# A two-layer decoder step on one core: ten homes for value pages, key loads between the last query panels' loads, and the w_uk absorption with the tokens stationary

## The chip, the cores and the metric

The kernel runs on one core of one Trainium2 chip. The metric is the device time of one execution in microseconds. "The kernel before" is the version ahead of the change, "after" the one with it.

## The reference, cut to what matters

A decoder step of two layers (an even one with sliding-window attention and a spatial gate, an odd one with a short convolution and latent attention, MLA), each between two feed-forward blocks. 512 prompt tokens and 8 sequences of 4 new tokens (32 sample tokens) pass together, 544 tokens. The change lies in the odd layer. There each head's query part `q_nope` is multiplied into the 256-wide latent space, and the sample tokens then attend over 16 cached pages of 128 tokens per sequence:

```python
ckv = rms_norm(c_kv, kv_norm)
q_abs = jnp.einsum('bshn,chn->bshc', q_nope, w_uk)          # absorption
...
past_ckv = pool_ckv[page_table].reshape(bd, past, c)         # 8 sequences x 16 pages
past_kpe = pool_kpe[page_table].reshape(bd, past, ROPE_DIM)
kc = jnp.concatenate([past_ckv, ckv], axis=1)
sc = mla_scores(q_abs, q_pe, kc, kp)                         # (q_abs . kc + q_pe . kp) * scale
p = jax.nn.softmax(sc, axis=-1)
o_lat = jnp.einsum('bhqj,bjc->bqhc', p.astype(kc.dtype), kc)
o = jnp.einsum('bshc,chv->bshv', o_lat, w_uv)
```

For the prompt tokens the kernel multiplies the latents into per-head keys and values instead, and attends in four blocks of 128.

## The kernel before, in words

All weights go through TensorE in "panels": SyncE loads a panel into `raw`, ScalarE rounds it into an upper half `w_hi`, VectorE writes the remainder `w_lo`, and TensorE makes three products for each tile (`panel`, L555 to L575). There are two slots for each buffer, so the load of panel n waits until `w_lo` of panel n-2 is done. Each engine's queue is written out by hand and is worked through in order; semaphores join them.

The odd layer (`odd()` of each engine) has 21 panels `odd_in`, eight panels `w_uq` (one for each query head, six tiles each), then the attention, then eight panels `odd_out`, of which SyncE loads the first two ahead of the attention. While `w_uq` runs, VectorE writes `qf` for each head (`q_done`) and, after head 2, the normalised latents `ckv` (`ckv_done`, L1671).

Between the last `w_uq` panel and the attention loop TensorE does: `nope_keys` (the prompt's keys, L777; ScalarE copies them to `kf`, `kf_done`), `mla_score(0)` (the scores of prompt head 0, L801), `absorb` (L828 to L842: for each of eight heads five products with `w_uk_t` stationary and the 32 sample tokens moving; VectorE copies the results to `qa` and `qa_new`, `qa_done`), `mla_values_of(j)` (the prompt's values, L788; ScalarE copies them, `vm_done`), `turn_new`, `score_new`, `turn_new_probs` and `new_values` (the attention of the sample tokens among themselves, L848 to L874).

The loop `attend()` has eight turns, h = 0 to 7. Turn h takes prompt head h (`mla_turn` transposes, `mla_score(h+1)`, `mla_values(h)`) together with one "row" of the sample attention: `score_row(h)` (L889) scores 4 pages of 4 sequences, `turn_row(h-1)` and `value_row(h-1)` (L904, L916) multiply the row before with its values. Two groups of four sequences with four rows each make eight rows. After turn 7 come the last `turn_row`, one piece of the output panels (`out_begin(0)`), and the last `value_row`.

Pages come by the page table. Key group u (0 to 31; four pages, 576 KB, one sequence's part of a row) is loaded by SyncE in `load_keys` into one of six slots; a slot is free when group u-6 has been scored. Value group u (four pages, 512 KB; four groups make a row) is loaded by GpSimd in `load_vals` into one of eight slots (`V_SLOTS`); slot u % 8 is free when group u-8 has been multiplied (`valued`). Slots 4 to 7 lie in the space of prompt heads 0 to 3 (`qk`), so groups 4 to 7 wait for `mla_scored` of those heads. Before the four DMAs of a group its queue reads four page numbers into registers (`page_numbers`, L452).

## Time and profile before

| | us |
|---|---|
| median of 3 runs | 2236.66 |
| lowest and highest run | 2235.36, 2239.82 |
| the profiled execution: its time | 2237.81 |
| the profiled execution: its span in the trace | 2236.2 |

The times of the trace's rows are microseconds from the start of the span. TensorE is busy 97% of the span, VectorE 46%, ScalarE 32%, GpSimd 12%; its mean granted clock is 0.979 of full speed. The attention stage of the odd layer lies between about 1605 and 1782.

### The profile page before, as it was taken

What the parts mean: (1) busy time and instruction counts of PE and PEld (TensorE: products, weight loads), DVE (VectorE), ACT (ScalarE), POOL (GpSimd) and SP (SyncE); (2) the same over time, 40 slices, a digit from 0 to 9 for tenths busy, and PEclk for the clock granted to TensorE, in tenths of its full rate; (3) what the DMA queues carried; (4) which work ended last, traced back from release to release, by engine and by line L of the source; (5) the groups of instructions that cost most, each with busy time, mean ns of one, the idle gap of its engine ahead of it and who ended that gap; (6) DMA issues with size and microseconds to landing.
All of it is one profiled execution on the core that took longest, in us unless ns stands there. A gap on an engine that the chain in (4) does not pass through costs nothing.

```text
span 2236.2 us, 41468 instructions
## 1 busy us (share of the span) xinstructions
PE 2161.2 (97%) x16686; PEld 2066.0 (92%) x16686; DVE 1032.4 (46%) x1299; ACT 707.4 (32%) x910; POOL 275.4 (12%) x285
## 2 busy tenths in 40 slices
PE   7999999999899999999999999999997899999997
PEld 7999999997799999999999999999843599999997
DVE  5442444555564424446443344656733364433444
ACT  5531222323444412223441222222333234412221
POOL 1001001300130000013000000404125330000003
PEclk9999999996899999999999999999989999999999
DMA  3234223221032222222222222222359522222221
GB/s 128 85 103 129 85 84 100 89 103 33 20 107 93 99 80 82 87 100 69 87 101 85 77 92 97 84 94 81 121 168 286 171 86 86 100 87 76 92 97 66
DMA packets 68854, 218.63 MB, mean 98 GB/s; under 512 B 10669, under 2 KB 23021, under 8 KB 68688
## 3 DMA queue, kind: packets, MB, share of 16 engines
q1 hardware_dynamic: 59440, 192.70, 26.2%
q0 software_dynamic: 9328, 24.75, 4.2%
q8 instruction: 58, 0.95, 0.2%
q14 instruction: 28, 0.23, 0.0%
HBM read 212.65 MB, written 5.78 MB: 98 GB/s over the span
## 4 chain that ended last, share of the span: by engine, by line
PE 89%; DVE 3%; issue 2%; DMA 2%; ACT 2%; SPq 1%; POOLq 1%; POOL 0%; DVEq 0%; ACTq 0%
PE ps L570 83%; DMA raw<-down 1%; DVE rinv L1282 1%; DVE w_lo L1272 1%; POOLq L452 1%; PE ps L889 1%; ACT prob L1090 1%; SPq L466 1%; PE ps L659 0%; PE ps L788 0%; PE ps L658 0%; DMA vals<-pool_v 0%; DMA keys<-pool_kt 0%; PE ps L685 0%; SPq L452 0%
## 5 line engine op out<-in xcount | busy, mean ns | idle before, releaser
L570 PE MATMUL ps<-hx_hi,w_hi 128*128 128x272 f32 x3376 | 702.5, 289 | 16.9 <-DVE hx_lo L1293 13.6
L1023 ACT ACTIVATE w_hi<-raw 128x1024 fp32r<-128x1024 f32 (+2 forms) x299 | 335.9, 1124 | 1183.7 <-PE ps L570 1162.3
L570 PE MATMUL ps<-hx_hi,w_lo 128*128 128x272 f32 x3376 | 699.5, 289 | 0.0
L570 PE MATMUL ps<-hx_lo,w_hi 128*128 128x272 f32 x3376 | 696.8, 288 | 0.0
L570 PEld LDWEIGHTS ps<-hx_hi,w_hi 128*128 128x128 f32 x3376 | 531.7, 188 | 20.8 <-issue 14.5
L570 PEld LDWEIGHTS ps<-hx_lo,w_hi 128*128 128x128 f32 x3376 | 531.2, 189 | 0.0
L570 PEld LDWEIGHTS ps<-hx_hi,w_lo 128*128 128x128 f32 x3376 | 527.8, 189 | 0.0
L1272 DVE TENSOR_TENSOR w_lo<-raw,w_hi 128x1024 fp32r<-128x1024 f32 (+2 forms) x299 | 423.1, 1415 | 118.7 <-ACT w_hi L1023 118.5
L570 PE MATMUL ps<-hid_hi,w_hi 128*128 128x272 f32 x1408 | 291.5, 288 | 4.5 <-DVE w_lo L1272 4.5
L570 PE MATMUL ps<-hid_lo,w_hi 128*128 128x272 f32 x1408 | 291.4, 288 | 0.0
L570 PE MATMUL ps<-hid_hi,w_lo 128*128 128x272 f32 x1408 | 291.4, 288 | 0.0
L570 PEld LDWEIGHTS ps<-hid_hi,w_hi 128*128 128x128 f32 x1408 | 220.2, 188 | 4.7 <-issue 4.7
L570 PEld LDWEIGHTS ps<-hid_hi,w_lo 128*128 128x128 f32 x1408 | 220.3, 188 | 0.0
L570 PEld LDWEIGHTS ps<-hid_lo,w_hi 128*128 128x128 f32 x1408 | 220.2, 188 | 0.0
L1300 DVE SCALAR_TENSOR_TENSOR x<-ps,x 128x544 f32 (+1 forms) x80 | 57.9, 724 | 305.1 <-PE ps L570 305.1
L1317 DVE TENSOR_TENSOR up<-ps,rinv 128x544 f32<-128x544 f32 x88 | 63.7, 724 | 291.5 <-PE ps L570 291.5
L1314 DVE TENSOR_TENSOR gate<-ps,rinv 128x544 f32<-128x544 f32 x88 | 63.7, 724 | 232.8 <-PE ps L570 231.9
L1735 POOL TENSOR_TENSOR sumsq<-x 128x544 f32<-128x544 f32 x7 | 7.6, 1091 | 1271.9 <-DVE x L1300 1267.8
L1740 POOL TENSOR_TENSOR sumsq<-sumsq,square 128x544 f32<-128x544 f32 x49 | 113.6, 2319 | 3.9
L486 POOL DMA_DIRECT2D vals<-pool_v x128 | 69.2, 541 | 111.4 <-issue 99.7
L1293 DVE SCALAR_TENSOR_TENSOR hx_lo<-x,gains,hx_hi 128x544 fp32r<-128x544 f32 (+1 forms) x48 | 78.9, 1648 | 0.1
L1054 ACT ACTIVATE hid_hi<-prod 128x544 f32 (+1 forms) x88 | 58.1, 660 | 48.2 <-DVE prod L1320 47.2
(279 smaller groups left out, 1583.1 us busy)
## 6 DMA issues: line engine op xcount, KB each, us to landing
raw<-gu SPq DMA_DIRECT2D x176, 512.0 KB, 3.2
raw<-down SPq DMA_DIRECT2D x64, 704.0 KB, 4.0
keys<-pool_kt SPq DMA_DIRECT2D x128, 144.0 KB, 4.4
vals<-pool_v POOLq DMA_DIRECT2D x128, 128.0 KB, 4.5
raw<-odd_in SPq DMA_DIRECT2D x21, 512.0 KB, 3.2
raw<-even_in SPq DMA_DIRECT2D x14, 512.0 KB, 3.2
raw<-even_out SPq DMA_DIRECT2D x8, 512.0 KB, 3.2
raw<-odd_out SPq DMA_DIRECT2D x8, 512.0 KB, 3.4
```

What stands on the lines that cost most here:

```text
L452: return nc.values_load_multi_w_load_instructions(table[0:1, at:at + 4], engines=(eng.engine,), min_val=0, max_val=N_POOL - 1)[1]
L466: eng.dma_start(keys[u % K_SLOTS][:, i], d["pool_kt"][bass.ds(page, 1)].rearrange("a p j c -> (a p) j c"))\
L486: eng.dma_start(vals[u % V_SLOTS][:, b], d["pool_v"][bass.ds(page, 1)].rearrange("a p c -> (a p) c"))\
L570: last = pe.matmul(acc[slot][0:m, a, 0:TH], w, r[:, t, a * TH:(a + 1) * TH], start=(begin and t == tiles[0] and one == 0), stop=((end if s ...
L1023: act.activation(w_hi[slot][:, 0:cols], raw[slot][:, 0:cols], ACT.Copy).then_inc(w_hi_done, 1)
L1054: act.activation(tile_of(hid_hi, i), prod[:], ACT.Copy).then_inc(hid_hi_done, 1)
L1272: dve.tensor_tensor(w_lo[slot][:, 0:cols], raw[slot][:, 0:cols], w_hi[slot][:, 0:cols].bitcast(F32), ALU.subtract).then_inc(w_lo_done, 1)
L1293: dve.scalar_tensor_tensor(out=tile_of(hx_lo, m), in0=tile_of(x, m), scalar=gains[:, norm, bass.ds(m, 1)], in1=tile_of(hx_hi, m).bitcast(F ...
L1300: dve.scalar_tensor_tensor(out=xm, in0=acc_of(slot), scalar=factor, in1=xm, op0=ALU.mult, op1=ALU.add)\
L1314: dve.tensor_tensor(halves(gate[:]), acc_of(n0 % 2), halves(rinv[:]), ALU.mult).then_inc(acc_read, 1)
L1317: dve.tensor_tensor(halves(up[:]), acc_of((n0 + 1) % 2), halves(rinv[:]), ALU.mult).then_inc(acc_read, 1)
L1740: pool.tensor_tensor(sumsq[:], sumsq[:], square[:], ALU.add).then_inc(sumsq_step, 1)
```

## The change

Value pages: there are now 12 slots, of which ten are in use at any time ("homes"). `VAL_HOME` gives group u the home u % 10; from group 20 on homes 0 and 1 are replaced by 10 and 11. Homes 0 and 1 lie in the part of `mix_hi` and `mix_lo` that prompt heads 4 to 7 fill later, 2 to 5 in space that is free otherwise, 6 to 11 in the space of heads 0 to 5, with a wait for those heads' scores. GpSimd loads value groups 0 and 1 at the start of the odd layer; group 2 waits for the last query head.

Key pages: SyncE loads key groups 0, 1 and 2 between the loads of the last `w_uq` panels; group 0 waits for the latents (`ckv_done`), group 2 for the convolution state's store.

Absorption: `absorb` now has one product for each head, with the head's 32 sample tokens stationary and the 256 latents moving, written to four groups of 32 rows in two banks. It stands between the second and third `nope_keys`. VectorE copies the result to `qt`, and `absorb_turn` transposes it with ten transposes after `mla_score(0)`. All four `mla_values_of` now follow it, ahead of `turn_new` and `score_new`; `turn_new_probs` and `new_values` move into turn 0 of `attend()`. Their banks in PSUM change accordingly, as do ScalarE's and VectorE's orders.

```diff
-V_SLOTS = 8
-HEAD_SLOTS = 4
+V_SLOTS = 12
+HEAD_SLOTS = 6
...
+        VAL_HOME = []
+        for u in range(GROUPS * PAGES):
+            home = u % 10
+            if home < 2 and u >= 2 * 10:
+                home += 10
+            VAL_HOME.append(home)
+
+        def uses_before(u):
+
+            return VAL_HOME[:u].count(VAL_HOME[u])
...
             if u == 0:
                 eng.wait_ge(table_landed, 16)
+                eng.wait_ge(ckv_done, KT)
+            if u == 2:
+                eng.wait_ge(stored_conv, 32)
+            if u == 3:
                 eng.wait_ge(q_done, HEADS)
-                eng.wait_ge(stored_conv, 32)
             if u == 4:
                 eng.wait_ge(qa_done, 1)
             if u >= K_SLOTS:
@@ -468,23 +488,26 @@
 
         def load_vals(eng, u):
 
+            home = VAL_HOME[u]
             if u == 0:
                 eng.wait_ge(table_landed, 16)
+                eng.wait_ge(panel_done, S_ODD)
+            if u == 2:
                 eng.wait_ge(q_done, HEADS)
-            if u == 1:
+            if u == 3:
                 eng.wait_ge(w_lo_done, ODD_OUT + 2)
-            if u == 3:
+            if u == 5:
                 eng.wait_ge(kf_ready, HEADS // 2)
-            if 4 <= u < 4 + HEAD_SLOTS:
+            if uses_before(u) == 0 and home >= 6:
                 eng.wait_ge(qa_done, 1)
-                eng.wait_ge(mla_scored, BLOCKS * (u - 3))
-            if u >= V_SLOTS:
-                before = u - V_SLOTS
+                eng.wait_ge(mla_scored, BLOCKS * (home - 5))
+            if uses_before(u):
+                before = max(v for v in range(u) if VAL_HOME[v] == home)
                 for b in range(GB):
                     eng.wait_ge(valued[b], GROUPS + before + 1)
             for b, page in enumerate(page_numbers(eng, DB * PAGES + 4 * u)):
-                eng.dma_start(vals[u % V_SLOTS][:, b], d["pool_v"][bass.ds(page, 1)].rearrange("a p c -> (a p) c"))\
-                   .then_inc(vals_landed[u % V_SLOTS], 16)
+                eng.dma_start(vals[home][:, b], d["pool_v"][bass.ds(page, 1)].rearrange("a p c -> (a p) c"))\
+                   .then_inc(vals_landed[home], 16)
...
-            load_matrix(ODD_UQ, d["w_uq"])
+            load_matrix(ODD_UQ, d["w_uq"], 0, 6)
+            load_keys(sp, 0)
+            load_matrix(ODD_UQ, d["w_uq"], 6, 7)
+            load_keys(sp, 1)
+            load_matrix(ODD_UQ, d["w_uq"], 7)
+            load_keys(sp, 2)
             load_matrix(ODD_OUT, d["odd_out"], 0, 2)
 
-            for u in range(GROUPS * ROWS * GB):
+            for u in range(3, GROUPS * ROWS * GB):
...
                 if 3 * h + k:
                     pe.wait_ge(mla_copied, 3 * h + k)
+                else:
+                    pe.wait_ge(qa_done, 1)
...
             def absorb():
 
-                pe.wait_ge(kf_done, HEADS + 1)
                 pe.wait_ge(q_done, HEADS)
                 for h in range(HEADS):
-                    q_h = qf[0:NOPE, h, SEQ:T]
+                    q = NS * (h % 4)
+                    pe.matmul(ps[q:q + NS, 6 + h // 4, 0:KV_LORA], qf[0:NOPE, h, SEQ:T], w_uk_t[:, h, :], start=True, stop=True)\
+                      .then_inc(absorbed, 1)
+
+            def absorb_turn():
+
+                pe.wait_ge(absorb_copied, 2)
+                for g in range(2):
                     for j in range(2):
-                        pe.matmul(ps[0:QK, 4, (j * HEADS + h) * NS:(j * HEADS + h + 1) * NS], w_uk_t[:, h, j * QK:(j + 1) * QK], q_h,
-                                  start=True, stop=True)
-                    pe.matmul(ps[0:NOPE, 5, h * NS:(h + 1) * NS], w_uk_t[:, h, 2 * QK:KV_LORA], q_h, start=True, stop=True)
+                        pe.transpose(ps[0:QK, 3, (2 * j + g) * P:(2 * j + g + 1) * P], qt[:, g, j * QK:(j + 1) * QK], ident[:])
+                    pe.transpose(ps[0:NOPE, 6, g * P:(g + 1) * P], qt[:, g, 2 * QK:KV_LORA], ident[:])
                     for c in range(KT):
-                        last = pe.matmul(ps[:, 6, (c * HEADS + h) * NS:(c * HEADS + h + 1) * NS], w_uk_t[:, h, c * P:(c + 1) * P], q_h,
-                                         start=True, stop=True)
+                        last = pe.transpose(ps[:, 7, (2 * c + g) * P:(2 * c + g + 1) * P], qt[:, g, c * P:(c + 1) * P], ident[:])
                 last.then_inc(qa_ready, 1)
...
+                    if h == 0:
+                        turn_new_probs()
                     if h + 1 < HEADS:
                         mla_score(h + 1, 1)
                     mla_turn(h, 2)
+                    if h == 0:
+                        new_values()
...
+                absorb()
                 nope_keys(2)
                 nope_keys(3)
                 mla_score(0)
-                absorb()
-                mla_values_of(0)
+                absorb_turn()
+                for j in range(BLOCKS):
+                    mla_values_of(j)
                 turn_new()
                 score_new()
-                mla_values_of(1)
-                mla_values_of(2)
-                turn_new_probs()
-                mla_values_of(3)
-                new_values()
...
+                dve.wait_ge(absorbed, HEADS)
+                dve.wait_ge(acc_read, ODD_OUT)
+                for g in range(2):
+                    dve.tensor_copy(qt[:, g, :], ps[:, 6 + g, 0:KV_LORA]).then_inc(absorb_copied, 1)
                 mla_maxima(0)
                 dve.wait_ge(qa_ready, 1)
...
+            load_vals(pool, 0)
+            load_vals(pool, 1)
...
-            for u in range(GROUPS * PAGES):
+            for u in range(2, GROUPS * PAGES):
                 load_vals(pool, u)
```

The instruction order, in three places. The first is SyncE's queue, where the last panels of `w_uq` and the first of `odd_out` are loaded. Before:

```order
L500 DMA raw_54<-w_uq 128x768 [waits w_lo_done]
L500 DMA raw_55<-w_uq 128x768 [waits w_lo_done]
L500 DMA raw_54<-w_uq 128x768 [waits w_lo_done]
L500 DMA raw_55<-odd_out 128x1024 [waits w_lo_done]
L500 DMA raw_54<-odd_out 128x1024 [waits w_lo_done]
L452 TENSOR_LOAD table [waits stored_conv,q_done,table_landed]
```

After, from the load of the sixth `w_uq` panel over the first key group to the next panel load:

```order
L523 DMA raw_54<-w_uq 128x768 [waits w_lo_done]
L469 TENSOR_LOAD table [waits ckv_done,table_landed]
L469 ISA x8
L486 ISA
L486 DMA keys_152<-pool_kt 96x384
L486 ISA
L486 DMA keys_152<-pool_kt 96x384
L486 ISA
L486 DMA keys_152<-pool_kt 96x384
L486 ISA
L486 DMA keys_152<-pool_kt 96x384
L523 DMA raw_55<-w_uq 128x768 [waits w_lo_done]
```

Eight instructions of reading registers and four DMAs (`keys<-pool_kt`) now stand between two panel loads, and the first register load waits for `ckv_done`.

The second is TensorE's queue behind the last query panel. Before, from the last two `nope_keys` (`w_uk`) over the scores of head 0 (`qk` alone) to the first head of the absorption (`w_uk_t`), which repeats for eight heads:

```order
L777 MATMUL ps<-ckv,w_uk 128x512 [waits kf_done]
L777 MATMUL ps<-ckv,w_uk 128x512
L801 MATMUL ps<-qk 128x512 [waits q_done,kf_done]
L801 MATMUL ps<-qk 128x384
L801 MATMUL ps<-qk 128x256
L801 MATMUL ps<-qk 128x128
L836 MATMUL ps<-qk,w_uk_t 96x32 [waits q_done,kf_done]
L836 MATMUL ps<-qk,w_uk_t 96x32
L838 MATMUL ps<-qk,w_uk_t 64x32
L840 MATMUL ps<-qk,w_uk_t 128x32 x2
```

After, from the first two `nope_keys` to the first transpose of the absorbed queries (`qt`):

```order
L805 MATMUL ps<-ckv,w_uk 128x512 x3
L862 MATMUL ps<-w_uk_t,qk 32x256 [waits q_done]
L862 MATMUL ps<-w_uk_t,qk 32x256 x7
L805 MATMUL ps<-ckv,w_uk 128x512 [waits kf_done]
L805 MATMUL ps<-ckv,w_uk 128x512
L805 MATMUL ps<-ckv,w_uk 128x512 [waits kf_done]
L805 MATMUL ps<-ckv,w_uk 128x512
L828 MATMUL ps<-qk 128x512 [waits q_done,kf_done]
L828 MATMUL ps<-qk 128x384
L828 MATMUL ps<-qk 128x256
L828 MATMUL ps<-qk 128x128
L870 MATMUL ps<-ident,qt 96x128 [waits absorb_copied]
```

The absorption moved ahead of the last two `nope_keys` and waits for `q_done`; what is left behind the scores are transposes that wait for VectorE's copies.

The third is GpSimd's queue at the start of the odd layer, behind the loads of `w_uk_t`, `cos` and `sin`. Before:

```order
L1813 DMA w_uk_t<-w_uk_t 64x2048 [waits panel_done]
L1813 DMA cos<-cos 128x544
L1813 DMA sin<-sin 128x544
L1735 TENSOR_TENSOR sumsq<-silu 128x544 [waits acc_read]
L1735 TENSOR_TENSOR square<-prod 128x544 [waits square_done,sumsq_step,acc_read]
L1740 TENSOR_TENSOR sumsq<-sumsq,square 128x544 [waits square_done]
```

After:

```order
L1852 DMA w_uk_t<-w_uk_t 64x2048 [waits panel_done]
L1852 DMA cos<-cos 128x544
L1852 DMA sin<-sin 128x544
L469 TENSOR_LOAD table [waits panel_done,table_landed]
L469 ISA x8
L509 ISA
L509 DMA vals_155<-pool_v 128x256
L509 ISA
L509 DMA vals_155<-pool_v 128x256
```

The first two value groups stand ahead of the squares of c_q; only the beginning of the first is shown.

## Rows read from the trace of the kernel before

**Rows 1.** The page's chain that ended last, by line.

```profile
PE ps L570 83%; DMA raw<-down 1%; DVE rinv L1282 1%; DVE w_lo L1272 1%; POOLq L452 1%; PE ps L889 1%; ACT prob L1090 1%; SPq L466 1%; PE ps L659 0%; PE ps L788 0%; PE ps L658 0%; DMA vals<-pool_v 0%; DMA keys<-pool_kt 0%; PE ps L685 0%; SPq L452 0%
```

**Rows 2.** TensorE's waits, 1640 to 1780: total us, times, longest.

```profile
PE ps L916 <- DMA vals<-pool_v: 11.5, 5, 3.6
...
PE ps L889 <- DMA keys<-pool_kt: 6.0, 6, 2.7
```

**Rows 3.** Windows, loads: length, busy by engine, PEclk, DMA share, GB/s.

```profile
1640.00:1650.00 10.00, 10.00 (x67) 4.45 (x66) 4.75 (x21) 5.25 (x15) 1.17 (x3) 1.00 0.01 3
1650.00:1675.00 25.00, 19.59 (x130) 9.71 (x132) 13.31 (x54) 11.29 (x32) 5.45 (x10) 1.00 0.66 203
1671.90:1748.00 76.10, 59.55 (x408) 26.92 (x408) 30.74 (x122) 25.69 (x76) 41.97 (x78) 0.93 1.03 280
1748.00:1773.20 25.20, 19.07 (x138) 10.09 (x138) 2.77 (x7) 4.31 (x9) 12.10 (x23) 0.86 0.52 151
```

**Rows 4.** GpSimd's timeline: start, us, instruction; value groups 3, 5, 7, 10, 31.

```profile
1622.80 2.29 POOL L486 DMA_DIRECT2D vals<-pool_v  x4 [1.36 <-issue]
...
1648.73 2.30 POOL L486 DMA_DIRECT2D vals<-pool_v  x4 [14.16 <-issue]
...
1671.90 2.30 POOL L486 DMA_DIRECT2D vals<-pool_v  x4 [11.66 <-issue]
...
1683.60 2.29 POOL L486 DMA_DIRECT2D vals<-pool_v  x4 [1.50 <-issue]
...
1768.96 2.29 POOL L486 DMA_DIRECT2D vals<-pool_v  x4 [1.81 <-issue]
```

**Rows 5.** TensorE's timeline: new_values, mla_turn, first key row, last value matmuls.

```profile
1642.43 1.06 PE L874 MATMUL ps<-ckv_new,p_st 32*32 32x256 f32 x16
...
1643.43 0.66 PE L811 MATMUL ps<-ident,p_mla 128*128 128x128 f32 x4
...
1646.88 1.50 PE L889 MATMUL ps<-keys,qa 96*32 96x512 f32 x12
...
1773.21 0.64 PE L916 MATMUL ps<-vals,p_st 128*32 128x256 f32 x8 [2.82 <-DMA vals<-pool_v]
```

**Rows 6.** Windows ahead of the attention loop, columns as in rows 3.

```profile
1616.09:1628.19 12.10, 12.10 (x82) 11.25 (x81) 2.17 (x10) 0.00 (x0) 5.55 (x11) 0.71 1.01 276
1628.19:1635.43 7.24, 7.24 (x55) 4.19 (x54) 2.02 (x6) 3.55 (x8) 2.15 (x4) 0.74 0.40 119
1635.43:1643.43 8.00, 8.00 (x33) 3.31 (x31) 2.11 (x11) 3.35 (x13) 0.00 (x0) 0.82 0.38 121
```

**Rows 7.** TensorE's timeline: start of the sixth query panel, and nope_keys.

```profile
1591.78 0.52 PE L570 MATMUL ps<-cq_hi,w_hi 128*128 128x272 f32 x2
...
1605.41 7.03 PE L777 MATMUL ps<-ckv,w_uk 128*128 128x512 f32 x16
```

**Rows 8.** Timeline, 1586 to 1597: SyncE, VectorE and ScalarE.

```profile
1587.00 5.08 SPq L500 DMA_DIRECT2D raw<-w_uq  x2
...
1587.75 1.48 DVE L1671 SCALAR_TENSOR_TENSOR ckv<-ckv,kv_gain,up 128x544 f32<-128x544 f32 x2
...
1591.90 0.85 ACT L1023 ACTIVATE w_hi<-raw 128x768 fp32r<-128x768 f32 x1 [4.35 <-PE ps L570]
...
1594.00 0.96 DVE L1272 TENSOR_TENSOR w_lo<-raw,w_hi 128x768 fp32r<-128x768 f32 x1
```

**Rows 9.** SyncE's timeline: the DMAs of key groups 9 and 10.

```profile
1661.70 1.82 SPq L466 DMA_DIRECT2D keys<-pool_kt  x4
1665.08 1.82 SPq L466 DMA_DIRECT2D keys<-pool_kt  x4
```

**Rows 10.** DMA issues of the page, and raw's time to landing, 1545 to 1610.

```profile
keys<-pool_kt SPq DMA_DIRECT2D x128, 144.0 KB, 4.4
...
vals<-pool_v POOLq DMA_DIRECT2D x128, 128.0 KB, 4.5
...
DMA to landing us min/median/max: 2.8/3.1/3.9
```

More of the change, by code:

```diff
@@ L855, in score_new @@
                         q, bb = NS * b, g * GB + b
-                        new = ps[q:q + NS, 5, g * NS:(g + 1) * NS]
+                        new = ps[q:q + NS, 7, g * NS:(g + 1) * NS]
                         for k in range(KT):
@@ L897, in turn_row @@
                 if r == 0:
-                    pe.wait_ge(vm_done, BLOCKS)
+                    pe.wait_ge(new_copied, 1)
                 else:
@@ L1228, in odd @@
                            .then_inc(mla_copied, 1)
+                        if h == 0 and c == 1:
+                            act.wait_ge(new_turned, 2)
+                            act.wait_ge(w_lo_done, ODD_OUT + 2)
+                            act.activation(p_st2[:].rearrange("p g r -> p (g r)"), ps[0:NS, 7, 0:GROUPS * P], ACT.Copy).then_inc(new_copied, 1)
                     if h + 1 < HEADS:
```

61 lines of the change are left out of this document (31 added, 30 removed).

## The prediction

> **What bounds the kernel now.** The chain of waits first: TensorE's panels (L570) hold most of the span, and behind them stand the register loads of the page tables on GpSimd's and SyncE's queues (L452, L466) [rows 1]. The reader is to see that a loop made of instruction issue is on the path. The table of waits puts it in the attention stage: five waits of TensorE for values, 11.5 us, six for keys, 6.0 us [rows 2]. The windows then show three phases. No transfer runs from 1640 to 1650, 203 GB/s to 1675, a full 280 GB/s (share 1.03) to 1748, and half of that until the last value lands [rows 3]. GpSimd's queue explains the ends: value group 3 is issued at 1622.80, group 5 at 1648.73, group 7 at 1671.90, since groups 4 to 7 go into head slots that are free only once heads 0 to 3 are scored; from group 7 on nothing holds it and it issues without pause to group 31 at 1768.96 [rows 4]. These are 24 intervals in 97.06 us, 4.04 each; undisturbed a group takes 1.50 + 2.29 = 3.79 us. TensorE's last value matmuls wait 2.82 us for that last group and start at 1773.21 [rows 5]. So the end of the stage is set by when this unbroken stream starts and by how many groups it has to issue.
>
> **Ahead of the stage.** Absorption runs from 1616.09 to 1628.19 at a granted clock of 0.71; the two stretches behind it run at 0.74 and 0.82 [rows 6]. From the last panel's end (1605.41) to the first key row (1646.88) it is 41.47 us [rows 5, 7].
>
> **Absorption.** Removed: 12.10 us. Added: 8 products of 256 columns, that is 16 instructions; the same shape and column groups, in `new_values`, takes 1.06 us for 16 [rows 5]. Bounds: 1.06, and four times that, 4.2, if the four 32-row groups did not run side by side; I take 1.06, since only the contraction depth differs. Ten transposes: four cost 0.66, ten 1.65 [rows 5]. Two VectorE copies of 256 columns lie while TensorE does the last two key products (`nope_keys`); if this cover went they would cost under 1 us. Net -9.4 us. The product now stands ahead of two `nope_keys` and waits for the last query head; I give it 0.3. The kf copies on ScalarE start as much later.
>
> **The value products of the prompt** move together and no longer stand between `score_new` and the first `mla_turn`. So what they covered is bare: 11 VectorE instructions, 2.11 us busy [rows 6] (mask, maxima, normalisation), with two hand-overs 2.4 us. The small new-token transposes and products only move into head 0; their wait for ScalarE's copy is covered by head 0's scores. Sum at the old clock: 41.47 - 9.4 + 0.3 + 2.4 = 34.8. At full clock the two stretches behind absorption, 7.24 us at 0.74 and 8.00 at 0.82, would be shorter by 7.24 x 0.26 + 8.00 x 0.18 = 3.3 [rows 6], so 31.5. I take a middle, 34.0: 7.5 us gained, bounds 4 and 10.
>
> **Key loads between the panel loads.** SyncE's order becomes: w_uq 5, keys 0, w_uq 6, keys 1, w_uq 7, keys 2, odd_out 0. Keys 0 waits for the latents (`ckv_done`), at 1587.75 + 1.48 = 1589.23, and w_uq 6 is queued behind it, now issued at 1587.00 [rows 8]. Each key group costs the queue 3.38 us (1661.70 to 1665.08), 1.82 of it the four DMAs, 1.56 the registers [rows 9]. So w_uq 6 leaves at 1592.6, and lands 3.1 us later, or 4.4 like a key page among its kind [rows 10]: 1595.7 to 1597.0. ScalarE's upper half (0.85) and VectorE's lower half (0.96) make it ready at 1597.6 to 1598.9. TensorE ends the panel before at 1596.3: 1591.78 plus 4.54, a third of the time to 1605.41 [rows 7]. A new stall of 1.3 to 2.6; with a slower first register load up to 4. I take 2.5. w_uq 7 leaves at about 1596, ready by 1602.2, wanted at 1603.4: hidden. odd_out 0 and 1 go later by two groups but are wanted only by ScalarE's queue after their panels; ready just in time. What is queued behind ScalarE's split of odd_out 1 are the kf copies, for which TensorE waits: with its cover gone a further 1 to 3 us. Value groups 0 and 1 go at the start of the odd mixer, 1 MB under panels; no one waits on GpSimd there before c_q's squares, twelve panels on. Nothing.
>
> Start of attention: 7.5 - 2.5 = **5.0 us earlier**.
>
> **Ten homes.** Slots of heads 0 to 3 now take groups 6 to 9. The event that released group 7, head 3's scores, now releases group 9. The uninterrupted stream has 22 intervals, not 24: 2 x 4.04 = **8.1 us**, on top of the 5.0. Do the homes hold it up? Group 10 needs row 0 consumed, which is done a row earlier; each later group needs a use ten groups back, 40 us earlier by the same pace. No. Last landing: 13.1 us earlier.
>
> TensorE's own route must allow it. It gains the start (5.0) and the value waits (11.5), 16.5 in all, so the stream still ends last, by 3 us. Bandwidth: SyncE's queue issues group 9 at 1661.70 and by its 3.38 us a group is at group 12 of 32 when the old stream starts [rows 9]; 20 key groups (576 KB) and 25 value groups (512 KB) [rows 10] are 24.9 MB, 89 us at 280 GB/s, against 97 + 4 to the last landing. After: 23 value groups, 23.9 MB, 85 us against 93. The stream stays later by 8. The Trainium skill (DMA: Bandwidth & Descriptors, section Where 436 GB/s comes from) puts a core's HBM limit at about 358 GB/s; no run here shows more than the 280 in this stage, and with 358 the transfers would need 67 us and leave the same sum.
>
> Against the profiled execution (span 2236.2, own time 2237.8): 2224.7. The median before is 1.15 lower: **2223.6 us**, -0.59%.
>
> **Rivals.**
> *Keys take over.* With value waits gone, both queues press on full DMA engines: 576 KB each 3.38 us and 512 KB each 3.79 would be 313 GB/s, more than the 280 seen. The longest key wait is 2.7 [rows 2]; if seven rows wait so, 18.9 instead of 6.0, TensorE's route loses 12.9 of its 16.5: 2233.1. For it: keys are released only one and a half rows ahead. Against: value groups yield as well.
> *Panels starve (slower).* If SyncE's key groups delay each of the four last panels by 3.38 us (none overlaps), that is 13.5, and the stall lets the clock fall: three panels of 4.54 at half rate are 13.6 more. Beside the forecast's 2.5 this is +24.6: 2248. It decides from a total of 15.6 us late panels and clock. For it: the clock does fall in this part of the program, to 0.71 on the mean of the absorption [rows 6]. Against: w_uq 7 has slack by the times above, and VectorE and ScalarE have idle time. The Trainium skill says of the clock that the default state is throttled and activity releases it (TensorE: Matmul & The Clock Gate, section What's actually happening); that a stall in the panels does this, no row here shows.
> *All goes well.* No stall (2.5), full clock (2.4), and the stream at 3.79 (22 x 0.25 = 5.5): 2213.2.
> *The change doesn't do it:* value groups wait elsewhere and only the 4 us worst-case head gain less 4 of stall is left: no change, 2236.
>
> **How the numbers follow.** Forecast 0.62, keys 0.15, all well 0.12, starving 0.06, nothing 0.05. Range 2216 to 2232: it leaves out starving, nothing, the worst of keys and the very best. 0.2% is 4.5 us, about what can be told here from no change. Faster: 0.62 + 0.12 + 0.10 of keys = 0.84; same 0.09; slower 0.07.
>
> **What would show it.** Group 9 issued about 1667, group 31 about 1756, last value matmuls near 1760 (not 1773.21). Absorb 1.1 us and its ten transposes 1.7. A wait of TensorE for w_lo of 1.3 to 4 in the seventh query panel. First key row near 1642. The value waits fewer, key waits not above 10 us. It is wrong if TensorE's key waits exceed 10, if more than one query panel stalls, or if GpSimd pauses after group 10.

## The result, and the profile after

| | before | after |
|---|---|---|
| median of 15 runs each, us | 2239.82 | 2234.23 |
| lowest and highest | 2235.36, 2243.79 | 2230.18, 2239.90 |
| profiled execution, time and span | 2237.81, 2236.2 | 2234.23, 2232.6 |

After is 0.9976 of before, 95% interval 0.9969 to 0.9984: 5.6 us faster in the medians, 0.24%, with an interval from 0.16% to 0.31%. Forecast was 0.59% and 2223.6 with a range of 2216 to 2232: the sign was right, the size was not.

The page's chain that ended last, by line, answers [rows 1]:

```profile
PE ps L598 83%; DMA keys<-pool_kt 1%; SPq L486 1%; DMA raw<-down 1%; DVE rinv L1315 1%; SPq L469 1%; PE ps L921 1%; DVE w_lo L1305 1%; ACT prob L1123 1%; PE ps L687 0%; PE ps L686 0%; PE ps L713 0%; ACT w_hi L1056 0%; PE ps L609 0%; PE ps L815 0%
```

The value side is gone from it (GpSimd's queue and the value pages); the key pages and SyncE's issue of them stand second and third. The lines L921 (key rows) and L948 (value matmuls) of after are L889 and L916 of before. TensorE's waits from 1585 to 1790 in after (total us, times, longest), against [rows 2]:

```profile
PE ps L921 <- DMA keys<-pool_kt: 17.3, 8, 4.0
...
PE ps L598 <- DVE w_lo L1305: 4.4, 3, 2.4
PE ps L840 <- DVE p_mla L1589: 2.4, 1, 2.4
...
PE ps L862 <- DVE qk L1698: 1.5, 1, 1.5
```

No wait for values is left of the 11.5 us, and the waits for keys (L921) rose from 6.0 to 17.3: 17.5 us together before, 17.3 after. Pieces of the chain in that stage say the same (start, us, what): TensorE's key rows stand directly behind transfers of 5.9 to 8.0 us.

```profile
1699.02 5.88 DMA keys<-pool_kt
1704.94 2.24 PE ps L921 x14
1713.60 7.91 DMA keys<-pool_kt
1721.55 1.94 PE ps L921 x14
...
1730.95 8.04 DMA keys<-pool_kt
1739.04 3.65 PE ps L921 x14
```

Windows of after, columns as in [rows 3]; the first lies ahead of the loop, the others answer to the phases of [rows 3]:

```profile
1614.07:1620.70 6.63, 5.33 (x10) 1.94 (x9) 0.76 (x2) 2.41 (x5) 3.79 (x7) 0.74 0.61 187
1640.00:1650.00 10.00, 10.00 (x68) 4.83 (x66) 6.49 (x27) 4.43 (x14) 2.23 (x4) 0.92 0.21 66
1650.00:1675.00 25.00, 21.68 (x163) 10.30 (x163) 12.38 (x50) 10.25 (x30) 6.57 (x12) 1.00 0.72 213
...
1668.71:1748.00 79.29, 62.09 (x404) 27.33 (x404) 29.89 (x119) 24.26 (x71) 43.54 (x81) 0.89 1.01 271
```

The loads have the same three phases as before, and in the full one they move 271 GB/s, close to the 280 of before (this window starts with the first unhindered group, as the one of before does; from 1675 to 1700 it is 280 too, as shown below). GpSimd's first unhindered group (9) and its last (31), and TensorE's timeline from the seventh query panel on, against [rows 4, 5, 7]:

```profile
1668.71 2.30 POOL L509 DMA_DIRECT2D vals<-pool_v  x4 [11.22 <-issue]
...
1756.67 2.29 POOL L509 DMA_DIRECT2D vals<-pool_v  x4 [1.80 <-issue]
```

```profile
1598.79 0.52 PE L598 MATMUL ps<-cq_hi,w_hi 128*128 128x272 f32 x2 [2.43 <-DVE w_lo L1305]
...
1607.90 3.60 PE L805 MATMUL ps<-ckv,w_uk 128*128 128x512 f32 x8
1613.00 1.07 PE L862 MATMUL ps<-w_uk_t,qk 64*32 64x256 f32 x16 [1.50 <-DVE qk L1698]
1614.00 5.40 PE L805 MATMUL ps<-ckv,w_uk 128*128 128x512 f32 x8
...
1643.83 2.78 PE L921 MATMUL ps<-keys,qa 96*32 96x512 f32 x24
...
1768.34 1.93 PE L948 MATMUL ps<-vals,p_st 128*32 128x256 f32 x32
```

The row of the last value matmuls has to be read with care. In after it stands for all 32 of the last row, in [rows 5] only for the last eight, behind their wait; the other 24 of before stand in a line of their own:

```profile
1768.88 1.50 PE L916 MATMUL ps<-vals,p_st 128*32 128x256 f32 x24
```

So the starts of the two rows (1773.21 and 1768.34) are not the same event, and their ends are compared instead: 1773.85 before and 1770.27 after. The first key row starts 3.05 us earlier than before, and the last value matmuls end 3.58 us earlier, without a wait. That is what the span keeps (3.6). The loop itself, from the first key row's start to the end of the last value matmuls, went from 126.97 to 126.44 us: it gained next to nothing. Ahead of the loop, the rows show what the early key loads did: a stall of 2.43 in the seventh query panel, then a wait of 1.50 for the last query head, and after it the second half of `nope_keys` in 5.40 us at a clock of 0.74 where the first took 3.60.

Why the last head is late is seen on the three other engines (SyncE, ScalarE, VectorE, one fence each):

```profile
1593.24 0.43 SPq L523 DMA_DIRECT2D raw<-w_uq  x1
1595.23 1.83 SPq L486 DMA_DIRECT2D keys<-pool_kt  x4
1597.11 0.43 SPq L523 DMA_DIRECT2D raw<-w_uq  x1
1599.09 1.82 SPq L486 DMA_DIRECT2D keys<-pool_kt  x4
1600.96 2.43 SPq L523 DMA_DIRECT2D raw<-odd_out  x2
```

```profile
1606.38 1.06 ACT L1056 ACTIVATE w_hi<-raw 128x1024 fp32r<-128x1024 f32 x1 [4.38 <-DMA raw<-odd_out]
```

```profile
1607.47 1.23 DVE L1305 TENSOR_TENSOR w_lo<-raw,w_hi 128x1024 fp32r<-128x1024 f32 x1 [2.23 <-ACT w_hi L1056]
...
1612.23 0.72 DVE L1698 TENSOR_TENSOR qk<-qk,silu 32x544 f32<-32x544 f32 x1
```

`odd_out` 0, issued behind key group 2, lands 5.4 us later. VectorE's queue has its lower half (L1305) ahead of the rotation of the last heads (L1698), so the last head is done at 1612.95, and the absorption, which stands ahead of two `nope_keys` now, waits for it.

### The profile page after: what moved, and what is told of

Its sections match the earlier page's. It is cut to its first block, busy times and chain, and to the rows that moved or that the text cites. A ratio compares the mean times of both kernels' runs of the same rounds, so it can differ in the third digit from the quotient of the medians.

```text
span 2232.6 us, 41359 instructions
## 1 busy us (share of the span) xinstructions
PE 2152.0 (96%) x16632; PEld 2057.4 (92%) x16632; DVE 1033.2 (46%) x1301; ACT 707.5 (32%) x910; POOL 275.4 (12%) x285
## 4 chain that ended last, share of the span: by engine, by line
PE 88%; DVE 4%; DMA 3%; SPq 2%; ACT 2%; issue 1%; DVEq 0%; ACTq 0%
PE ps L598 83%; DMA keys<-pool_kt 1%; SPq L486 1%; DMA raw<-down 1%; DVE rinv L1315 1%; SPq L469 1%; PE ps L921 1%; DVE w_lo L1305 1%; ACT prob L1123 1%; PE ps L687 0%; PE ps L686 0%; PE ps L713 0%; ACT w_hi L1056 0%; PE ps L609 0%; PE ps L815 0%
## 5 line engine op out<-in xcount | busy, mean ns | idle before, releaser
L598 PE MATMUL ps<-hx_hi,w_hi 128*128 128x272 f32 x3376 | 702.4, 289 | 16.9 <-DVE hx_lo L1326 13.6
L1305 DVE TENSOR_TENSOR w_lo<-raw,w_hi 128x1024 fp32r<-128x1024 f32 (+2 forms) x299 | 423.2, 1415 | 125.8 <-ACT w_hi L1056 125.7
```

What stands on the lines that cost most here:

```text
L598: last = pe.matmul(acc[slot][0:m, a, 0:TH], w, r[:, t, a * TH:(a + 1) * TH], start=(begin and t == tiles[0] and one == 0), stop=((end if s ...
L1305: dve.tensor_tensor(w_lo[slot][:, 0:cols], raw[slot][:, 0:cols], w_hi[slot][:, 0:cols].bitcast(F32), ALU.subtract).then_inc(w_lo_done, 1)
```

## Experiments

Each kernel of this section has 5 to 12 executions, timed together with the kernel before. Ratios are to those runs of before, since its medians lie between 2238.66 and 2241.09. A ratio is not the quotient of the two medians and can differ from it (e1's medians give 0.9957, its ratio is 0.9946). Traces are single executions, and their first query panels start up to 4.2 us apart, so the table gives stretches: **head**, from the first query panel's start (1567.48 before, 1567.32 after) to the first key row, and **loop**, from there to the end of the last value matmuls (start and length of their last line). Six kernels with the same head (e1, e4, e7, e8, e10, e14) have 70.3 to 71.6 us there, so a difference of 1 us between two traces says little.

| kernel | median us | ratio, 95% interval | head | loop | key / value waits |
|---|---|---|---|---|---|
| before | | 1 | 79.40 | 126.97 | 6.0 / 11.5 |
| after | 2234.23 | 0.9976 (0.9969-0.9984) | 76.51 | 126.44 | 17.3 / 0 |
| e1 keys late | 2230.35 | 0.9946 (0.9933-0.9959) | 70.30 | 129.15 | 15.8 / 0 |
| e2 eight homes | 2236.37 | 0.9979 (0.9967-0.9990) | 75.17 | 127.12 | 15.7 / 1.8 |
| e3 homes alone | 2238.27 | 0.9990 (0.9979-1.0001) | 81.82 | 124.86 | 14.0 / 0 |
| e4 seven keys | 2227.66 | 0.9941 (0.9928-0.9953) | 71.63 | 123.99 | 1.0 / 16.9 |
| e5 half values | 2227.81 | 0.9947 (0.9934-0.9961) | 76.95 | 121.71 | 7.5 / 0 |
| e6 fixed pages | 2222.58 | 0.9923 (0.9910-0.9936) | 73.78 | 120.45 | 13.0 / 0 |
| e7 absorb alone | 2229.41 | 0.9956 (0.9943-0.9969) | 71.24 | 126.86 | 12.9 / 5.2 |
| e8 shared end | 2222.94 | 0.9929 (0.9916-0.9943) | 71.14 | 119.40 | 1.5 / 13.1 |
| e9 true pages | 2227.03 | 0.9946 (0.9933-0.9960) | 73.64 | 116.63 | 12.9 / 0 |
| e10 = e8, registers first | 2223.71 | 0.9935 (0.9922-0.9949) | 70.86 | 121.11 | 2.5 / 9.6 |
| e11 = after, registers first | 2233.90 | 0.9973 (0.9962-0.9985) | 73.12 | 126.17 | 13.6 / 0 |
| e12 keys behind w_uq | 2242.28 | 1.0007 (0.9997-1.0017) | 78.95 | 130.08 | 17.7 / 0 |
| e13 odd_out first | 2232.89 | 0.9969 (0.9960-0.9979) | 76.09 | 126.98 | 14.1 / 0 |
| e14 values first | 2225.36 | 0.9932 (0.9920-0.9945) | 71.17 | 123.38 | 10.6 / 0 |

The letters of the theories are those of the expectations from e5 on (e1 to e4 use theirs otherwise, each explained where it stands): A, the shared engines set the pace; B, late slots; C, the queues' issue; D and E, what the early key loads cost.

### The parts one by one: e1, e2, e3, e7

e1 is after with key groups 0 to 2 loaded where they were before:

```diff
-            load_matrix(ODD_UQ, d["w_uq"], 0, 6)
-            load_keys(sp, 0)
-            load_matrix(ODD_UQ, d["w_uq"], 6, 7)
-            load_keys(sp, 1)
-            load_matrix(ODD_UQ, d["w_uq"], 7)
-            load_keys(sp, 2)
+            load_matrix(ODD_UQ, d["w_uq"])
```

> The changed kernel with its key groups 0 to 2 loaded where they were before: after the first two odd_out panels, behind the last query head. Theory A (the early key loads buy nothing, since the six key slots were full and waiting well before the first key row in both kernels, and only hold up the seventh query panel): the 2.7 us stall in the query panels and about 1.2 us of the longer wait of the absorption for the last query head go, so some 3 to 4 us faster than the changed kernel, 0.15% faster again; key waits in the loop stay near 17 us. Theory B (the early keys relieve the stage): slower than the changed kernel by 1 us or more, with the first key row waiting for its keys.

e2 is after with eight homes and no early value groups:

```diff
-            home = u % 10
-            if home < 2 and u >= 2 * 10:
-                home += 10
+            home = 2 + u % 8
```

> The changed kernel with eight value homes as before (groups 0 to 3 outside the heads' space, 4 to 7 in heads 0 to 3, none loaded at the start of the odd layer); early keys and new absorption kept. Theory A (value groups and key groups share one pipe, so the homes only turned value waits into key waits): TensorE's value waits come back to about 11 us, its key waits fall to about 6, and the time is within 3 us of the changed kernel. Theory B (the homes bring what the prediction gave them, 8 us, and something else took it away): 6 to 10 us slower than the changed kernel.

e3 is before with `VAL_HOME` and the early value groups 0 and 1 alone:

> The kernel before with the ten value homes and the two early value groups alone; keys and absorption as before. Theory A: value waits near 0, key waits up to 15 or more, time 0 to 3 us below before. Theory B: 6 to 9 us below before.

e7 has both edits, e1's and e2's, so of the change only the absorption and the moved products remain:

> The new absorption and the moved value products alone: eight value homes, no early value loads, key loads where they were before the change. The kernel before took 79.40 us from the start of the first query panel to the first key row; with the key loads late this should be 70.3. If the parts add up (homes alone gave 0.999, absorption plus homes 0.9946), the total is 0.9957 of the kernel before, about 2230.5, and the first key row 9 us earlier. Rival: with two homes fewer the value stream starts as late as head 3's scores allow and keeps its 24 intervals, so value waits come back at 10 us or more and the total is 0.998 (2235).

Absorption alone gives 0.9956 (0.9957 expected), more than the whole change. With the homes added it is 0.9946 (e1), an interval that overlaps e7's, and the loop of e1's trace is 2.3 us longer than e7's; the homes alone give 0.9990 (e3), an interval that holds 1; after without its homes gives 0.9979 (e2), against after's 0.9976. So no gain of the homes is shown.

e2 and e7 also show what the homes do not explain. e2's theory A was right on the time and wrong on the waits: it expected 11 us of value waits to come back and 6 of key waits, and e2 has 1.8 and 15.7; e7 has 5.2 and 12.9. With eight homes and the new absorption most of the waits are on the keys already. e3 gets there with the homes alone (14.0 and 0, as its theory A expected). Either edit turns waits for values into waits for keys, and neither shortens the loop by more than 2.1 us in its trace.

Adding the early key loads to e1 gives after: 0.9976, a loss. The two intervals are apart, so the loss is shown, but its size is uncertain: 6.7 us by the ratios, 3.9 by the medians (3 to 4 expected), 3.5 by head and loop of the two traces. e1's timeline of TensorE shows the head without them, to be held against after's rows above:

```profile
1602.90 3.59 PE L797 MATMUL ps<-ckv,w_uk 128*128 128x512 f32 x8
1606.69 1.07 PE L854 MATMUL ps<-w_uk_t,qk 64*32 64x256 f32 x16 [0.20 <-DVE qk L1690]
1607.69 3.70 PE L797 MATMUL ps<-ckv,w_uk 128*128 128x512 f32 x8
```

From the first query panel (1564.97) `nope_keys` starts at 37.93, as before the change; in after at 40.58. No wait for the last head is left to speak of, and the second half takes 3.70 at full clock. The head is 6.21 us shorter than after's, the loop 2.7 longer; whether the early keys won that back cannot be told, as e2's loop, with early keys, is no shorter than e7's without them. Homes alone (e3) shortened the loop by 2.1 us, but its head is 2.4 longer at the same work, at a clock of 0.67 in 1615 to 1635 where before's trace has 0.74; with only one trace of each this is no effect of the homes that could be called shown.

### Keys or values: e4, e14

e4 is e1 with a seventh key slot in the space of heads 0 and 1, and eight value homes at a time:

```diff
-K_SLOTS = 6
-V_SLOTS = 12
-HEAD_SLOTS = 6
+K_SLOTS = 7
+V_SLOTS = 10
+HEAD_SLOTS = 4
...
+            if u == 6:
+                eng.wait_ge(mla_scored, BLOCKS * 2)
```

> The changed kernel with the keys loaded late as in the first run, and a seventh key slot in the space of heads 0 and 1 in place of two value homes (eight homes: six outside the heads, then heads 2 and 3; homes 0 and 1 move to heads 4 and 5 from group 16). Theory A1 (the loop is bound by the time from the release of a key slot over SyncE's issue to the landing, with six slots for four groups a row): key waits fall from 17 to under 9 us and it is 4 us or more faster than the first run. Theory A2 (it is bound by the bytes of both streams at about 280 GB/s, whatever the slots): within 2 us of the first run, waits moved from keys to values.

TensorE's waits of e4 for values and of e1 for keys:

```profile
PE ps L943 <- DMA vals<-pool_v: 16.9, 7, 3.7
```

```profile
PE ps L913 <- DMA keys<-pool_kt: 15.8, 8, 4.2
```

One more slot for keys and two fewer for values turned all of the key waits back into value waits. e14 (below e8, from which it was made) turned them again, to 10.6 for keys and none for values. Through before, after, e1 to e4 and e7 the sum is 14.0 to 18.1 us, however it is shared out. The time did not settle e4's two theories: 2.7 us below e1 in the medians, where A1 had 4 or more and A2 within 2, and the ratios overlap. The waits moved to the values, as A2 had it.

### Is it the bytes? e5, e6, e9

e5 moves half of each value page and leaves out the rest of the rows:

```diff
-                eng.dma_start(vals[home][:, b], d["pool_v"][bass.ds(page, 1)].rearrange("a p c -> (a p) c"))\
+                eng.dma_start(vals[home][0:64, b], d["pool_v"][bass.ds(page, 1), 0:64].rearrange("a p c -> (a p) c"))\
```

> The changed kernel, but each value page load brings only 64 of its 128 rows and the value matmuls contract over those 64, so half of the value rows are left out of the attention. Same number of DMAs, matmuls, waits and slots; value bytes of the loop halved. Theory A (one pipe for both streams: the engines at a share of 1.0 and 271 GB/s set the pace): the key waits of TensorE fall from 17.3 us to under 5, the share between 1670 and 1748 falls to about 0.8, and the loop is then held by GpSimd's issue alone, 22 intervals at 3.8 instead of 4.0: last value matmuls about 5 us earlier, total about 2229. Theory B (key loads start too late because their slots are freed late, bytes do not matter): key waits stay above 13 us, last value matmuls and total within 2 us of the changed kernel.

e6 takes the page numbers 4u to 4u+3 as constants, e9 the true ones:

```diff
-            for i, page in enumerate(page_numbers(eng, 4 * u)):
+            for i, page in enumerate(TABLE[4 * u:4 * u + 4]):
```

> The changed kernel, but page numbers are constants written in the program and no longer read from the table into registers, so it gathers other pages than asked for; bytes, slots, DMA counts and waits are the same. SyncE loses 1.56 us per key group, GpSimd 1.50 us per value group. Theory A (the pipe sets the pace): GpSimd issues sooner but the data lands no sooner; share stays at 1.0, TensorE's waits in the loop stay at 10 us or more, last value matmuls at most 5 us earlier, total 2229 to 2234. Theory C (the issue of the two queues sets the pace, as the prediction had it): 22 value intervals shrink from 4.0 to about 2.5 us, TensorE's waits fall under 5 us, the loop ends 10 us or more earlier, total 2224 or less.

> The changed kernel with the page numbers of the table written into the program as constants, in the table's own scattered order, so only the register loads are gone (1.56 us per key group, 1.50 per value group). It separates the two differences of the kernel with fixed pages (2222.58): no register loads, and neighbouring pages. Theory C (what that kernel gained came from the queues issuing sooner while the loop fills, 1645 to 1675): total 2221 to 2225, rate from 1645 to 1675 above 250 GB/s, peak again 300 or more. Theory A' (neighbouring pages move faster, 319 GB/s in place of 271 to 285): peak stays at 270 to 290, TensorE's waits for keys 13 us or more, total 2227 to 2232.

With half the value bytes the waits are 7.5 (the row is of e5), although it is value loads that were cut and keys that were waited for:

```profile
PE ps L921 <- DMA keys<-pool_kt: 7.5, 5, 2.8
```

So the two streams share one resource. The Trainium skill says that (DMA: Bandwidth & Descriptors, section Issuing engines are not separate DMA queues): loads started by different engines end up on the same 16 DMA engines and interleave there. The trace agrees, with this row and with the flip between e1 and e4. The key waits lie between theory A (under 5) and theory B (above 13); the loop is 4.7 us shorter than after's and the total 2227.81, as A had them (about 5 and 2229), and the clock in 1670 to 1748 was 0.84 against after's 0.89 in 1668.71 to 1748, so part of the gain may have gone into slower matmuls.

But that resource has no fixed rate. The windows 1675 to 1700 of after and of e9 at full share:

```profile
1675.00:1700.00 25.00, 17.60 (x100) 7.59 (x99) 8.13 (x30) 7.69 (x21) 13.06 (x25) 0.86 1.00 280
```

```profile
1675.00:1700.00 25.00, 15.43 (x94) 6.27 (x98) 8.22 (x33) 7.20 (x23) 14.03 (x27) 0.85 1.05 314
```

and the key loads issued in 1670 to 1748 (count, size, median us to landing), after first:

```profile
keys<-pool_kt SPq DMA_DIRECT2D x76, 144.0 KB, 4.9
```

```profile
keys<-pool_kt SPq DMA_DIRECT2D x63, 144.0 KB, 8.6
```

Without register loads the queues run further ahead, each load takes longer, and the engines move 314 GB/s at nearly the same share. e9 did this with the table's own scattered pages, so the like rate of e6 was not owed to neighbouring pages: in the rate theory A' falls.

What made the rate higher is not shown, since a second thing changed with it. In these 25 us value loads (GpSimd's queue, software_dynamic) are 49% of after's bytes and 60% of e9's. The rows give packets, MB and share of the 16 engines, those of after, then those of e9:

```profile
q1 hardware_dynamic: 2701, 3.56, 50.7%
q0 software_dynamic: 1247, 3.43, 49.0%
```

```profile
q0 software_dynamic: 1726, 4.69, 59.1%
q1 hardware_dynamic: 2383, 3.14, 45.7%
```

And e8 (below) still reads its registers, yet moves 322 GB/s at a share of 0.96 at the end of its loop, where only value loads are issued:

```profile
1740.00:1750.00 10.00, 8.77 (x72) 3.59 (x70) 1.01 (x3) 1.58 (x3) 4.69 (x9) 1.00 0.96 322
```

So a stream with more value loads in it may be the cause as well as the missing register loads.

Neither kernel fits one theory. e6 has A's waits (13.0, where C had under 5) and C's total (2222.58). e9 has C's rate, and a median of 2227.03, at the lower edge of what A' had (2227 to 2232) and outside C's 2221 to 2225. Its profiled execution is the fastest of its five (2220.32): there the loop is 9.8 us shorter than after's, with 12.9 us of key waits still in it. By the ratios (0.9946 and 0.9976, intervals apart) e9 is about 6.7 us faster than after, roughly half of the 13.9 between the two profiled executions. That removing the register loads gains is shown; that the stage was held by both, the bytes and the issue of them, is the reading that fits e5, e6 and e9 best, not one that a single run proves.

### Where issue decides: e8, e10, e11, e14

e8 is e4 with three value groups moved to SyncE's queue, behind its last key group:

```diff
+            for u in (27, 29, 31):
+                load_vals(sp, u)
...
-            for u in range(2, GROUPS * PAGES):
-                load_vals(pool, u)
+            for u in range(2, GROUPS * PAGES):
+                if u not in (27, 29, 31):
+                    load_vals(pool, u)
```

> The kernel with seven key slots and late key loads (2227.66, 16.9 us of value waits), with value groups 27, 29 and 31 issued by SyncE behind its last key group instead of by GpSimd. SyncE's last key group is issued at 1731 and then its queue is idle to 1760, while the engines carry 150 and 107 GB/s from 1740 to 1760. Theory C' (at the end of the loop GpSimd's issue of about 3.8 us a group is what TensorE waits for): last value group issued about 1743 instead of 1755, value waits down by 6 to 9 us, total about 2222. Theory A (the pipe still decides at the end): value waits stay at 14 us or more, total 2226 to 2229.

e4's last value group was issued at 1754.84. In e8 SyncE's and GpSimd's last rows are:

```profile
1735.62 9.90 SPq L510 DMA_DIRECT2D vals<-pool_v  x12
```

```profile
1745.71 2.29 POOL L510 DMA_DIRECT2D vals<-pool_v  x4 [1.50 <-issue]
```

Value waits fell by 3.8 where 6 to 9 were expected, the loop by 4.6, and the median is 2222.94 against e4's 2227.66, as theory C' had it. But their ratios, 0.9929 and 0.9941, have intervals that overlap; the step from e4 to e8 is shown by one trace of each, not by the totals. e8 is the best kernel found that reads the page table: 0.9929 of before, where after is 0.9976, the intervals well apart.

e10 and e11 put the register loads ahead of the wait for the slot, in e8 and in after:

```diff
+            pages = page_numbers(eng, 4 * u)
...
-            for i, page in enumerate(page_numbers(eng, 4 * u)):
+            for i, page in enumerate(pages):
```

> The kernel with a shared end (2222.94), with each group's register loads ahead of the wait for its slot on both queues, so that they run while the queue would wait. Theory C (issue late after a slot is freed costs, while the engines are not full): SyncE waits for slots 4 times and GpSimd at least twice in this stage, each issue 1.5 us sooner; loop 2 to 3 us shorter, total about 2220. Theory A (the pipe decides): the same data lands at the same times, total 2222 to 2224.

> The changed kernel (2234.23) with each group's register loads ahead of the wait for its slot on both queues. In the query panels the early key group then holds the queue only 1.82 us behind the latents instead of 3.38: the stall for the seventh panel's weights falls from 2.4 to about 1, the later ones shrink too. Theory C: key waits (17.3 us) fall by up to 1.56 for each of SyncE's five slot waits, first key row 3 us earlier, total about 2228. Theory A: the key waits stay within 2 us of 17.3, only the head gains, total 2230 to 2232.

Neither total can be told from its parent's. e10's 2223.71 is what theory A had; its loop is 1.7 us longer than e8's, not 2 to 3 shorter. e11's 2233.90 is above both theories (2228, and 2230 to 2232). e11's trace has a head shorter by 3.4 us and key waits of 13.6, but that execution is the fastest of its seven (2228.42 against a median of 2233.90), so its gain is not established. What can be said: putting the registers ahead of the waits did not do what removing them did in e9 (the two intervals are apart). A likely reason, not tested, is that in GpSimd's unbroken stream there is no wait to hide them behind.

> The kernel with a shared end (2222.94), with heads 0 and 1 given to value groups 6 and 7 and heads 2 and 3 to the seventh key slot, which is then first used by key group 14. GpSimd can issue groups 6 and 7 once heads 0 and 1 are scored, about 10 us sooner than now, in the stretch from 1630 to 1645 in which the engines carry next to nothing; key group 6 goes into slot 0 once row 0 is scored, at nearly the time it has now. Theory A (what limits the loop is how many bytes must move after the engines are full): 1 to 1.5 MB move ahead of it, at 285 GB/s 3 to 5 us less, value waits 13 to about 9, total about 2219. Rival: key waits come back with the later seventh slot, total 2222 to 2225.

e14's edit gives value groups 6 and 7 the space of heads 0 and 1, and the seventh key slot that of heads 2 and 3, with a list `KEY_HOME`:

```diff
+        KEY_HOME = [u % 6 for u in range(14)] + [6]
+        while len(KEY_HOME) < ALL_ROWS * GB:
+            KEY_HOME.append(KEY_HOME[len(KEY_HOME) - 7])
```

The rival held: key waits came back (10.6), total the same as e8's within the intervals.

### What the early key loads cost: e12, e13

e12 puts key groups 0 to 2 behind w_uq 7, e13 only group 2 behind `odd_out` 0 and 1:

```diff
             load_matrix(ODD_UQ, d["w_uq"], 7)
-            load_keys(sp, 2)
             load_matrix(ODD_OUT, d["odd_out"], 0, 2)
+            load_keys(sp, 2)
```

> The changed kernel with key groups 0 to 2 behind w_uq 7, still ahead of odd_out 0 and 1. No key group stands ahead of a query panel. Theory D (the early key loads cost by two separate delays: 2.65 us of stall in the query panels, and odd_out's late arrival, behind which the last query head is finished late, with the lower clock after it): the stall goes and the second part stays, first key row about 73.9 us after the first query panel's start (76.5 changed kernel, 70.3 with keys late), total about 2231.5. Theory E (all of it follows from the stall): first key row at 70.3, total about 2228.

> The changed kernel with key group 2 behind odd_out 0 and 1; groups 0 and 1 stay between the query panels. Theory D (what the early key loads cost beside the stall is odd_out's late arrival: VectorE finishes the last query head behind it, TensorE waits for that head ahead of the absorption and its clock falls): the stall of 2.4 us stays, the wait ahead of the absorption falls from 1.5 to 0.2, the four key products behind it run in 3.7 us and not 5.4, first key row 73.1 us after the first query panel's start as in the two kernels that issue sooner, total about 2231. Theory E' (the stall in the panels makes the clock fall later): wait 0.2 but the products at 5.4, first key row at 75 or more, total 2234.

e12 shows the second delay by itself, and far larger than either theory had it: head 78.95 where D had 73.9 and E 70.3, total 2242.28 where they had 2231.5 and 2228. So D is right that the delay is separate from the stall, and wrong in its size: with three key groups ahead of it and not one, `odd_out` 0 comes later still. Its seventh panel does not stall (`nope_keys` starts 37.91 after the first query panel), and it is the slowest of all. VectorE and then TensorE:

```profile
1609.56 1.22 DVE L1303 TENSOR_TENSOR w_lo<-raw,w_hi 128x1024 fp32r<-128x1024 f32 x1 [5.93 <-ACT w_hi L1054]
```

```profile
1615.08 1.93 PE L860 MATMUL ps<-w_uk_t,qk 64*32 64x256 f32 x16 [5.08 <-DVE qk L1696]
1616.95 5.92 PE L803 MATMUL ps<-ckv,w_uk 128*128 128x512 f32 x8
```

Twelve key loads in one piece make `odd_out` 0 land near 1608; VectorE waits 5.93 for ScalarE's half of it, TensorE 5.08 for the head behind it, and what follows runs at a granted clock of 0.50 (1615 to 1620), the lower of the two levels: 1.93 us for the absorption that took 1.07. The Trainium skill (TensorE: Matmul & The Clock Gate, section What's actually happening) has throttled as the default and activity as what releases it; the trace agrees, the low stretch stands right behind TensorE's idle time, and in e1, whose absorption waits 0.20, the clock is full until 1625.

e13 takes away the `odd_out` delay and keeps the rest:

```profile
1598.12 0.52 PE L598 MATMUL ps<-cq_hi,w_hi 128*128 128x272 f32 x2 [3.21 <-DVE w_lo L1305]
...
1608.78 3.60 PE L805 MATMUL ps<-ckv,w_uk 128*128 128x512 f32 x8
1612.57 1.07 PE L862 MATMUL ps<-w_uk_t,qk 64*32 64x256 f32 x16 [0.20 <-DVE qk L1698]
1613.57 3.70 PE L805 MATMUL ps<-ckv,w_uk 128*128 128x512 f32 x8
```

The wait is 0.20 and the products take 3.70, as theory D has it. From `nope_keys` to the first key row it is 33.17 us against after's 35.93. But in this execution the stall was 3.21 and the panels behind it ran at 0.76 (1600 to 1605), so `nope_keys` itself began 42.92 after the first query panel, not 40.58, and head and total hardly moved. e2, with after's order of loads, shows the same in its trace: stall 2.85, 0.76 in 1598 to 1605, 42.43. The stall's price thus varies from 2.65 (after) to 5.0 us (e13) between these traces; what decides which was not tried. Theory D had a head of 73.1 and a total of about 2231; measured were 76.09 and 2232.89, and e13's ratio (0.9969) cannot be told from after's. The dearer stall accounts for 2.3 us of the missed head. What e13 shows is the mechanism, not a gain in time.

## Why the prediction was wrong, step by step

**The step that failed** is that TensorE's route gains "the start (5.0) and the value waits (11.5), 16.5 in all, so the stream still ends last, by 3 us". It won the value waits and lost 11.3 of the 11.5 to key waits. The rival *Keys take over* named this and forecast 18.9 us of key waits and 2233.1; measured were 17.3 and 2234.23. (Its forecast gain was 3.6 us; the spans differ by 3.6, the medians by 5.6.) It was given 0.15, against it that "value groups yield as well". In after they yield without cost: group 31 was issued at 1756.67, 11.67 us ahead of the matmuls of its row, while the key loads, released only one and a half rows ahead, are late eight times. The flip between e1 and e4, by one slot, and e5, in which halved value bytes took 9.8 us off the key waits, show that the two streams compete. The homes are not the only way to it: with eight homes e2 and e7 have 15.7 and 12.9 us of key waits. The bandwidth sum compared all bytes with 280 GB/s over the whole loop and so found 8 us to spare. It missed that a sum over the loop can have room while single key groups are late: TensorE asks for each group at a certain time, and a key group cannot be issued before its slot is free.

**The stream.** Group 9 was issued at 1668.71 (forecast 1667), group 31 at 1756.67 (1756), 22 intervals of 4.00 (4.04). This part of the sum was met to a microsecond, but the stream had ceased to be what the stage ends on: the last value matmuls ran without a wait from 1768.34 to 1770.27, where the forecast had 1760.

**Absorption.** 16 instructions in 1.07 us (1.06), the bare hand-over to VectorE 2.36 (2.4). The ten transposes took 1.1 (1.65), from 1622.96 to the next product at 1624.05. e7's head is shorter by 8.2 us, e1's by 9.1; the forecast said 7.5. Right in mechanism, and the size came out a little better than forecast.

**Early key loads.** Forecast: a stall of 2.5 and nothing else. The stall was 2.43, and w_uq 6 left at 1593.24 (1592.6). But the term was mis-sized: 6.2 us of head between e1 and after. 2.65 of it lie ahead of `nope_keys` and are the stall; the other 3.56 are `odd_out` and the clock behind its wait, of which the prediction said "wanted only by ScalarE's queue after their panels". It had looked for the danger behind ScalarE's split (the kf copies), while it lay behind VectorE's, which has its half of `odd_out` ahead of the last query head, and the absorption had just been moved in front to wait for that head (0.3 forecast, 1.50 measured, 5.08 in e12). So the start came 3.05 us earlier, not 5.0: 9.10 won by the absorption (e1), 6.21 lost to the early keys, and 0.16 by which after's first query panel started earlier.

**Homes.** Forecast 8.1 us of the 13.1. GpSimd's stream did start and end earlier, but the loop gained nothing by it, neither in e1 against e7 (129.15 and 126.86) nor in after against e2 (126.44 and 127.12), and the ratios of both pairs overlap.

**The sum** for TensorE's route is then 3.05 + 11.5 - 11.3 = 3.25, against 3.58 measured at the end of the last value matmuls and 3.6 in the span. The 0.3 between them hold whatever else changed in the loop, such as the small products moved into turn 0 and a granted clock of 0.89 where it was 0.93; they were not taken apart.

Open: whether the missing register loads or the mix of the two streams raised the rate in e6 and e9, and when a stall in the panels also brings the low clock.

## What to carry to other kernels

When two load streams share the DMA engines, a wait removed from one consumer must be looked for at the other; compare their sum, and change the share of slots once to see whether it flips. Before a load is put ahead of another in a queue, follow the delayed one through every engine's written order to whoever stands behind it, and not only to its own user. At the end of such a loop, see which queue has run dry: three groups moved to the idle one took 4.6 us off the loop in the traces. And where a trace puts instructions together in one row, compare ends, or the start of what follows: a row that was split by a wait does not start where the whole one does.

## What the runs showed of the hardware

At a share of 1.00 to 1.07 the engines moved 271 to 298 GB/s in windows of 20 us and more, in after with a median of 4.9 us from a key load's issue to its landing; where the queues issued without register loads (e6, e9) it was 307 to 319, in e9 with 8.6 us to landing, and 322 at a share of 0.96 over 10 us of e8 in which only value loads were issued. A load behind key groups took 5.4 us to land (`odd_out` 0 in after) where its kind took 3.1 in the median [rows 10].
